# Loading the first X tile from the SyncE queue instead of the GpSimd queue

**Trace summary.** The page is one execution under the profiler, slowest core; times in us unless marked ns, Lnnn a source line. Parts: engine busy times, 40 slices in busy tenths (PEclk is TensorE's granted clock), DMA queues, the critical chain, the costliest instruction groups (busy, mean ns, idle before and its releaser), DMA issues.

```text
span 1716.0 us, 28064 instructions; the slowest of 8 cores (1703.1 to 1716.0 us)
## 1 busy us (share of the span) xinstructions
PE 1623.4 (95%) x10312; PEld 882.1 (51%) x10312; DVE 921.6 (54%) x1793; ACT 564.4 (33%) x830; POOL 89.7 (5%) x136
## 2 busy tenths in 40 slices
PE   2889999799999999999999999999999999999996
PEld 1456556544646456464454444434646464564643
DVE  1375776745435365344667457756454343563455
ACT  1336567646111111115334353336541111111153
POOL 1000000600100000000000000000000000000000
PEclk8999999899999999999999999999999999999998
DMA  9966493174523155240475532263503020330023
GB/s 175 204 147 126 90 217 78 25 193 87 93 50 75 25 96 102 42 82 1 81 161 132 151 120 74 99 139 135 120 1 74 1 38 1 74 75 1 2 87 111
DMA packets 37781, 153.79 MB, mean 90 GB/s; under 512 B 3808, under 2 KB 11752, under 8 KB 24168
## 3 DMA queue, kind: packets, MB, share of 16 engines
q0 software_dynamic: 17664, 112.87, 31.5%
q1 hardware_dynamic: 19984, 39.13, 7.9%
HBM read 205.47 MB, written 19.07 MB: 131 GB/s over the span
## 4 chain that ended last, share of the span: by engine, by line
PE 84%; DMA 7%; DVE 4%; ACT 3%; issue 2%; SPq 1%; DVEq 0%; POOL 0%; ACTq 0%; POOLq 0%
PE PS L892 84%; DMA Wpw<-w_pw 3%; DMA ZR<-ZT 1%; DMA BBC<-BBR 1%; DVE X L1420 1%; DMA X<-xp 1%; ACT BBR L1286 1%; ACT V L1346 1%; DVE ST L1678 1%; DMA Wgu<-w_u 1%; DVE VNB L1417 0%; PE PS L1054 0%; DVE ST L1420 0%; DVE X L1412 0%; SPq L1875 0%
## 5 line engine op out<-in xcount | busy, mean ns | idle before, releaser
L1420 DVE SCALAR_TENSOR_TENSOR X<-PS,MOD,X 128x512 f32<-128x512 f32 (+4 forms) x488 | 282.6, 629 | 92.6 <-PE PS L892 91.5
L1332 ACT ACTIVATE SGT<-PS 128x512 f32<-128x512 f32 (+1 forms) x220 | 112.3, 514 | 662.0 <-PE PS L892 626.5
L1412 DVE TENSOR_TENSOR HID<-SGT,PS 128x512 bf16<-128x512 f32 (+1 forms) x220 | 127.5, 582 | 366.2 <-PE PS L892 340.3
L892 PE MATMUL PS<-HID,Wd 128*128 128x512 bf16 (+3 forms) x1792 | 320.0, 335 | 3.8 <-DVE HID L1412 3.1
L892 PEld LDWEIGHTS PS<-HID,Wd 128*128 128x128 bf16 x1792 | 173.2, 98 | 140.7 <-issue 9.7
L892 PE MATMUL PS<-Hf,Wg 128*128 128x512 bf16 (+1 forms) x880 | 175.3, 343 | 9.6 <-DVE SGS L1412 4.3
L892 PE MATMUL PS<-Hf,Wu 128*128 128x512 bf16 (+1 forms) x880 | 175.0, 343 | 0.8 <-DVE LN L1420 0.8
L892 PE MATMUL PS<-Hh,Wg 128*128 128x512 bf16 (+1 forms) x880 | 171.5, 338 | 0.0
L892 PE MATMUL PS<-Hh,Wu 128*128 128x512 bf16 (+1 forms) x880 | 171.5, 338 | 0.0
L892 PE MATMUL PS<-Hc,Wpw 128*128 128x512 bf16 x512 | 120.3, 395 | 8.0 <-DVE Hc L1420 6.5
L892 PEld LDWEIGHTS PS<-Hf,Wg 128*128 128x128 bf16 x880 | 86.7, 100 | 77.9 <-issue 11.6
(11 more groups left out here) (206 smaller groups left out, 1485.4 us busy)
## 6 DMA issues: line engine op xcount, KB each, us to landing
Wada<-w_ada POOLq DMA_DIRECT2D x24, 1024.0 KB, 10.6
Wgu<-scr_wu POOLq DMA_DIRECT2D x12, 1024.0 KB, 5.3
Wgo<-scr_wo POOLq DMA_DIRECT2D x12, 1024.0 KB, 5.9
Wg<-w_gate POOLq DMA_DIRECT2D x10, 1024.0 KB, 10.2
Wu<-w_up POOLq DMA_DIRECT2D x10, 1024.0 KB, 10.3
Wd<-w_down POOLq DMA_DIRECT2D x10, 1024.0 KB, 12.8
X<-xp SPq DMA_DIRECT2D x8, 1024.0 KB, 13.3
Wpw<-w_pw POOLq DMA_DIRECT2D x6, 1024.0 KB, 18.9
```

The costliest lines, as they stand in the source:

```text
L892: ins = pe.engine.matmul(out, lhsT=a, rhs=m, start=(start and i == 0), stop=(stop and i == n - 1))
L1332: a.activation(out=SGT[place][hc % 2][:, 0:n], in_=PS[:, b1, 0:n], func=AF.Silu).then_inc(*ACT.did('sg', l, u, sub, hc))
L1412: return v.tensor_tensor(out=out, in0=in0, in1=in1, op=op)
L1420: return v.scalar_tensor_tensor(out=out, in0=in0, scalar=s, in1=in1, op0=op0, op1=op1)
```

**Timings so far.**

| what | value |
|---|---|
| time, three runs | 1711.62, 1714.72, 1716.45 us (median 1714.72) |
| profiled execution, span of its slowest core (core 7) | 1716.0 us |
| spans of the eight cores | 1703.1 to 1716.0 us |
| PE busy | 1623.4 us, 95% |
| DVE busy | 921.6 us, 54% |
| ACT busy | 564.4 us, 33% |
| transfers of POOL (q0) | 112.87 MB, 31.5% of the engines' span |
| transfers of SP (q1) | 39.13 MB, 7.9% |

**Task.**

```
cs = jax.nn.silu(c)
for i in range(DEPTH):                       # DEPTH = 2
    mod = cs @ w_ada[i] + b_ada[i]           # (B, 6D), D = 1024
    sh1, sc1, g1, sh2, sc2, g2 = jnp.split(mod, 6, axis=-1)
    h = modulate(rmsnorm(x, norm_mix_g[i]), sh1, sc1)
    # i = 0: causal conv module (31 taps); i = 1: chunked gMLP
    ...
    x = x + g1[:, None, :] * out
    h = modulate(rmsnorm(x, norm_ffn_g[i]), sh2, sc2)
    x = x + g2[:, None, :] * swiglu(h, ffn_w_gate[i], ffn_w_up[i], ffn_w_down[i])
return rmsnorm(x, final_norm_g), ...
```

**Modification.** The two halves of X tile 0 (1024 KB each, features in groups of 4 x 128) are no longer issued by POOL. SP issues them when it meets `('x', 0)` in the list, and so ahead of CIN, PP and XS. On POOL the six weight loads are the first transfers, and `turn()` counts them alone. The semaphores `x0` and `x1` and those who wait for them stay. Tiles 1 to 3 stay on POOL.

```diff
--- before.py
+++ after.py
@@ -1775,14 +1775,11 @@
         for st in ORDER:
             k = st[0]
-            if k == 'x':
+            if k == 'x' and st[1]:
                 t = st[1]
-                for c in ((0, 4) if t == 0 else (0,)):
-                    i = c // 4 if t == 0 else t + 1
-                    n = 4 if t == 0 else KC
-                    turn()
-                    g.dma_start(out=x3(t, c, c + n), in_=xp_d[t, :, c:c + n, :]).then_inc(*C['x%d' % i].landed())
-                    begun(C['x%d' % i])
+                turn()
+                g.dma_start(out=x3(t), in_=xp_d[t]).then_inc(*C['x%d' % (t + 1)].landed())
+                begun(C['x%d' % (t + 1)])
             elif k == 'load':
@@ -1837,6 +1834,9 @@
         s = sp.engine
         for st in ORDER:
             k = st[0]
+            if k == 'x' and st[1] == 0:
+                for c in (0, 4):
+                    s.dma_start(out=x3(0, c, c + 4), in_=xp_d[0, :, c:c + 4, :]).then_inc(*C['x%d' % (c // 4)].landed())
             if k == 'start':
                 s.dma_start(out=CIN, in_=cin_d[:, :, :]).then_inc(*C['cin'].landed())
```

**Forecast.** Weight loads and full DMA engines bound the front, PE the span behind 74.4 us. The continuous PE stretch moves 18.7 later, less 1.7 (DVE) and 1.3 (clock): 1714.7 + 15.7 = 1730.4 us; range 1713 to 1739.

**Effect.** New time over old: 1.007, so slower.

The changed kernel takes 1727.53 us (median) against 1715.49 us; the ratio is 1.007, 95% interval 1.0058 to 1.0082, so 12 us slower (10 to 14).

The account below looks back on a forecast made before the run.

Parts of the forecast that it names:

- One record for one: At the start, SP's and POOL's DMA queues alternate single records; forecast 1730 us, chance 0.68 with q0 in by 5 us.
- Rival A: SP's queue gets several records a turn at the start: T about 14, 1709.3 us, 5.4 earlier; chance 0.17.
- When q0 starts: First record of POOL's weight queue q0, load issued at 1.59: between 4 and 6 us, 5.0 taken.
- How many X records pass before: X records through SP's queue before q0's first record: 300 taken, between some 130 and 566 reckoned from 2 to 5 us.
- The pace: SP's queue beside the weight stream at the start: 21.2 records a microsecond, the middle between 22.75 and 19.6.
- T: When CIN lands, until which ScalarE stands still: 43 us instead of about 3, bounds 25 and 50.
- the cap: Six weight loads use up their 890 records at 47 us; what is left of q1 then runs at the free pace.
- Rival B: One for one, but q0 starts late and X runs free meanwhile: T 25 to 31, 1713 to 1719 us; chance 0.15.
- The sign given for a late start: ScalarE's first table load at 25 to 31 us would show that q0 started later than taken.
- What hangs on T: ScalarE, DVE and PE work behind CIN: first projection at T + 17.6, then 32.5 us of PE work to the continuous stretch.
- What DVE gets back: DVE's waits of 0.62 for CTXF and 1.09 for ZR, behind w_pw1's last quarter, vanish: 1.7 us gained.
- The covers: Later weight loads, PP (some 3 us behind CIN) and XS land before they are needed, so their lateness costs nothing.

Follow-up runs that it names:

- e3: Against the changed kernel, each of the first six weight loads issued in four pieces of a quarter of the columns; ratio to before 1.0014 (1.0000 to 1.0027).
- e7: Against the changed kernel, CIN, PP and XS issued from ScalarE's own DMA queue, X halves alone in SP's; ratio to before 1.0030 (1.0014 to 1.0045).
- e1: Against the changed kernel, POOL's first weight load waits until both X halves have landed; ratio to before 1.0007 (0.9993 to 1.0022).
- e6: Against the changed kernel, POOL's first weight load waits for the first X half only; ratio to before 0.9995 (0.9984 to 1.0007).
- e8: Against the changed kernel, second X half goes first in POOL's queue, first half stays on SP; ratio to before 0.9996 (0.9983 to 1.0009).
- e4: Against the changed kernel, CIN alone goes ahead of the X halves in SP's queue; ratio to before 1.0098 (1.0068 to 1.0129).

**Why the prediction came out as it did.**

It forecast 1730.4 us, 15.7 more than before; 12.0 were measured, within the range and of the sign given. By its steps:

- *One record for one* was right, in the change itself (604 to 624), when the record's size was changed (e3) and with three queues (e7). Rival A needed several records a turn and didn't happen. The page "DMA: Bandwidth & Descriptors" of the Trainium skill, in its section on queues, rings and completion order, says that an engine drains a whole packet, typically 9 to 17 descriptors, from one queue before it switches. Equal totals would fit that too, as nine against nine. But in the five stretches of 0.8 us from 258 to 262 in the kernel before, the counts of q0 and q1 are 17 and 21, 21 and 19, 19 and 16, 16 and 17, 18 and 19: about one of each for each of the 16 engines, where turns of nine would hardly come so evenly. The measurement decides.
- *When q0 starts* failed: 5.0 was taken and 6 was the bound. The first weight record came at 7.1 on this core, past the bound; on four of the eight cores it came at 5.9, just within it. Issued at 1.55, the load waited 5.5 us here, longer than the four of the earlier trace rows. The first modulation weight, looked for near 13, landed at 16.5.
- *How many X records pass before* was mis-sized: 300 were taken, and some 500 to 560 passed on every core, whether the weights came in at 5.9 or at 7.5. The pace itself was as taken on this core, 287 by 5 us; the count at the weights' first record is what makes T too late in the forecast.
- *The pace* was a little high: SP's queue moved 624 / 30 = 20.8 a microsecond, against 21.2.
- *T*, CIN's landing, is therefore the term that came out wrong: 43 taken, 39.4 measured, from 25 to 50 allowed. From the measured terms, (1024 + 32 + 144 - 530) / 20.8 = 32.2 us behind 7.3, so 39.5. As taken, the terms gave 48, or 47 with the cap; 43 was a choice between 35 and 47, so that it came this near is in part luck. The cap, that the six weight loads run out first, played no part: the sixth landed at 51.2.
- *Rival B* happened by half: q0 came in as late as it supposed or later, but X ran at some 100 records a microsecond and not at the free pace, so T was 39 and not 25 to 31. The sign given for a late start, a table load at 25 to 31, would have missed it.
- *What hangs on T* was right: T + 17.6 gives 57.0 for the first projection, 56.73 measured. From there to the stretch 30.4 us were measured; 32.5 less 1.3 for the clock was the forecast, 31.2. The near match hides two misses. The clock did not become full throughout: it was granted at 0.50 (1.2 GHz) from 56.73 to 59.40 and, after PE had stood 2.2 us for the gate, again from 70.51 to 76.30, and at 0.84 in the mean of the stretch, as in before from 35.54 to 74.38 (0.85). The sixteen-matmul pieces gained (4.92 against 5.90, and 3.61 against 4.71), but the 48 matmuls took 13.45 against 12.21, so 0.8 came of it, not 1.3. And the sum of 32.5 adds up lengths of pieces that overlap by 0.15 us or so each, 1.1 in all (in the change the first piece ends at 61.65 and the next begins at 61.48).
- *What DVE gets back*, 1.7: from the start of the stretch to the first conv matmul it took 31.1 us instead of 33.0 (87.13 to 118.26, and 74.38 to 107.36), so 1.8. At the end of the span the cores differ by more than that, and whether it stays to the end is open: 12.75 less 1.8 would be 10.9, and 12.0 were measured.
- *The covers* held, but PP's only just: it landed 8 us behind CIN, at 47.4, not 3, as the weight loads had not run out by then, and DVE's first add of it came at 49.3. XS landed at 51.4 and held ScalarE 0.4 us, long before the gate at 69.7. The third quarter of w_pw1, issued at 49.83, came long before its use.
- *Rival A's price* was wrong: it took the free pace of the earlier trace rows for the start of the program. e1 shows 129 a microsecond there, and the three kernels without the starving (e1, e6, e8) gain nothing that can be measured, where A had 5 us. None of them is A itself, which holds nothing back.

**What to carry to other kernels.**

A transfer that is moved to another queue doesn't only change who issues it: beside a busy queue it moved, here, one record for each record of the other, so 2 KB runs next to 8 KB weight records got a small share of the engines (14% of their time), and all that stands behind it in its queue, however small, waits for it. Before such a move, count the records that will be left when the other queue comes in and divide by the other queue's pace, and look at who waits first for the last small load in that queue. Where the early load must come from the idle queue, hold the big stream back until most of it is through, or let the two halves go by the two queues; in this kernel that undid the harm, and neither way was faster than before.

**What was not expected of the hardware.**

- A weight load issued by POOL at 1.55 had its first records only at 5.9 to 7.5 us beside a full SP queue, where four microseconds passed in the like case of before. With both queues quiet it is some 2 us: the Wg load issued at 412.94 in the kernel before has no record up to 414.9 and nine by 415.5. A full neighbour alone doesn't explain the rest, as e6's load, issued at 9.18 while 408 records of X and what follows it passed by then, had its first at 11.6. Why is open.
- At the program's start SP's X load ran at some 100 records a microsecond, alone on the engines (529 from 2 to 7.3 us in the change, 575 from 2 to 8 in e1), against 195 later. From 8 to 12 us e1 moved 711, which is 178 a microsecond. Why it is slow at first is open; no run tests it.
- 200 records fewer at the head of SP's queue (e4) made X 14 us later, though only CIN's 68 KB had been put in front.
